# Gate and up products of the first feed-forward layer joined to 512 columns in all blocks, and a reordered layer-norm mean in the conv layer

### Which function is being tuned?

```python
def rms_norm(x, g):
    xf = x.astype(jnp.float32)
    y = xf * lax.rsqrt(jnp.mean(xf * xf, axis=-1, keepdims=True) + EPS)
    return (y * g.astype(jnp.float32)).astype(x.dtype)
...
def mixer_ab(h, w_in, sgu_g, sgu_b, sgu_w, sgu_bias, q_g, k_g, w_out):
...
    return jnp.concatenate([a_out, b_out], axis=-1) @ w_out

def mixer_cd(h, w_in, conv_c_w, conv_c_b, c_ln_g, c_ln_b, conv_d_w, w_out):
    proj = h @ w_in
    c = proj[..., :C_WIDTH] * jax.nn.sigmoid(proj[..., C_WIDTH:2 * C_WIDTH])
    c = causal_depthwise_conv(c, conv_c_w) + conv_c_b.astype(c.dtype)
    c = jax.nn.silu(layer_norm(c, c_ln_g, c_ln_b))
    gate_b, gate_c, hv = jnp.split(proj[..., 2 * C_WIDTH:], 3, axis=-1)
    d = gate_b * causal_depthwise_conv(gate_c * hv, conv_d_w)
    return jnp.concatenate([c, d], axis=-1) @ w_out

def swiglu(h, w_gate, w_up, w_down):
    return (jax.nn.silu(h @ w_gate) * (h @ w_up)) @ w_down
...
    for layer in range(DEPTH):
        i = layer // 2
        if layer % 2 == 0:
            h = rms_norm(x, ab_norm_g[i])
            x = x + mixer_ab(h, ab_w_in[i], sgu_norm_g[i], sgu_norm_b[i], sgu_w[i], sgu_bias[i],
                             q_norm_g[i], k_norm_g[i], ab_w_out[i])
        else:
            h = rms_norm(x, cd_norm_g[i])
            x = x + mixer_cd(h, cd_w_in[i], conv_c_w[i], conv_c_b[i], c_ln_g[i], c_ln_b[i],
                             conv_d_w[i], cd_w_out[i])
        h = rms_norm(x, ffn_norm_g[layer])
        x = x + swiglu(h, ffn_w_gate[layer], ffn_w_up[layer], ffn_w_down[layer])
```

### Which lines change?

The gate and up products of the first two blocks of the first feed-forward layer take both weights in one product of 512 columns (256 of gate, 256 of up), as the third block did with 384. The first block runs group by group over all eight chunks, and its chunks' slots are marked free together, after the last group; the second and the third block run pair by pair, and each pair of chunks is marked free after its products. SiLU and the multiplication follow group by group. The physical places of the first twelve slots are permuted, so that a gate chunk and its up chunk have an ascending distance. In the conv layer the bias is added in two halves, the mean of the convolution is formed ahead of the residual products and of a transposition, and two of the three taps of the short convolution go from GpSimd to VectorE. At the start six warm-up products more are issued (2 to 6, and 2 to 4). In the cut diff, names of semaphores that only shift their counts are left out.

```diff
-    return (11, 8, 0, 1, 3, 10, 5, 2, 7, 4, 9, 6)[s] if s < RING else s
+    return (11, 10, 0, 1, 2, 3, 5, 4, 7, 6, 9, 8)[s] if s < RING else s
...
 for _j in range(len(F0_BLOCKS)):
-    if F0_BLOCKS[_j] < F0_WIDE:
-        for _i, (_g, _u) in enumerate(zip(C_F0_GATE[_j], C_F0_UP[_j])):
-            FULL[_g] = FULL[_u] = ("pair_used", _i + 1)
-    else:
-        FULL[C_F0_GATE[_j][-1]] = ("gate_done", _j + 1)
-        FULL[C_F0_UP[_j][-1]] = ("up_done", _j + 1)
+    for _i, (_g, _u) in enumerate(zip(C_F0_GATE[_j], C_F0_UP[_j])):
+        FULL[_g] = FULL[_u] = ("group_done", 3 * _j + 3) if _j == 0 or _i == 3 else ("pair_used", 3 * _j - 2 + _i)
 for _j in range(9):
...
         F0_BANKS = ((3, 6, 7), (0, 1, 2), (3, 6, 7))
-        def f0_at(b, up, r):
-            if F0_BLOCKS[b] < F0_WIDE:
-                return F0_BANKS[b][r], XW * up
-            one, both, two = F0_BANKS[b]
-            if r == GROUPS - 1:
-                return both, XW * up
-            return (two if up else one), XW * r
...
+        def d_product(engine, to, d):
+            w = vecs[:, V_DW:V_DW + 4 * D_TAPS].rearrange("p (i d) -> p i d", d=D_TAPS)[:, :, d:d + 1]
+            return engine.tensor_tensor(to, yT[:, :, HALO - 2 + d:HALO - 2 + d + OWN], w.to_broadcast([P, 4, OWN]), ALU.mult)
         @block.gpsimd
...
             pool.wait_ge(yT_ready, 1)
-            for d in range(D_TAPS):
-                w = vecs[:, V_DW:V_DW + 4 * D_TAPS].rearrange("p (i d) -> p i d", d=D_TAPS)[:, :, d:d + 1]
-                ins = pool.tensor_tensor((d_acc if d == 0 else d_tap), yT[:, :, HALO - 2 + d:HALO - 2 + d + OWN],
-                                         w.to_broadcast([P, 4, OWN]), ALU.mult)
-                if d > 0:
-                    step(ins)
-                    ins = pool.tensor_tensor(d_acc, d_acc, d_tap, ALU.add)
-                if d < D_TAPS - 1:
-                    step(ins)
-            ins.then_inc(d_ready, 1)
+            d_product(pool, d_last, D_TAPS - 1).then_inc(d_ready, 1)
...
             def silu(b):
-                if F0_BLOCKS[b] == F0_WIDE:
-                    act.wait_ge(gate_done, b + 1)
-                else:
-                    act.wait_ge(pair_used, KD // 2)
                 act.wait_ge(norm_ready, 1)
                 if b >= 1:
                     act.wait_ge(h_ready, b)
-                for r in (2, 0, 1):
-                    bank, at = f0_at(b, 0, r)
-                    act.activation(sil_wide[:, XW * r:XW * (r + 1)], ps[:, bank, at:at + XW], ACT.Silu,
+                for r in range(GROUPS):
+                    act.wait_ge(group_done, GROUPS * b + r + 1)
+                    act.activation(sil_wide[:, XW * r:XW * (r + 1)], ps[:, F0_BANKS[b][r], 0:XW], ACT.Silu,
                                    scale=rstd[:, R_F0 + r:R_F0 + r + 1]).then_inc(silu_done, 1)
...
             pe.wait_ge(xT_loaded[0], 16)
-            warm(2)
+            warm(6)
             pe.wait_ge(piece_loaded[0], 16)
-            warm(2)
+            warm(4)
...
-            def f0_quads(b, up, r, c, k, first, last):
-                bank, at = f0_at(b, up, r)
+            def f0_quads(b, r, k):
+                gate, up = raw(C_F0_GATE[b][k // 2]), raw(C_F0_UP[b][k // 2])
                 n = F0_BLOCKS[b] // COLS
-                w = raw(c).rearrange("p (k j n) -> p k j n", k=2, j=COLS)
-                return quads(bank, at, n, xT_g, k, r, lambda j: w[:, k % 2, j, :], first, last, XW - n)
-            def gate_by_group():
+                both = ps[:, F0_BANKS[b][r], :].rearrange("p (e n) -> p e n", e=2)
+                for j in range(COLS):
+                    at = j % 2 * (XW - n)
+                    w = bass.AP(gate.tensor, gate.offset + (k % 2 * COLS + j) * n,
+                                [gate.ap[0], [up.offset - gate.offset, 2], [1, n]])
+                    ins = pe.matmul(both[G * j:G * (j + 1), :, at:at + n], xT_g[:, k, G * r:G * (r + 1)], w, start=k == 0,
+                                    stop=k == KD - 1, skip_group_check=True)
+                if k == KD - 1:
+                    ins.then_inc(group_done, 1)
+                return ins
+            def first_by_group():
...
                     pe.wait_ge(xT_ready, r + 1)
                     for k in range(KD):
-                        c = C_F0_GATE[0][k // 2]
                         if r == 0 and k % 2 == 0:
-                            pe.wait_ge(*raw_ready(c))
-                        ins = f0_quads(0, 0, r, c, k, k == 0 and r != 1, k == KD - 1)
-                        if r == GROUPS - 1 and k % 2 == 1 and k < KD - 1:
-                            ins.then_inc(chunk_done, 1)
+                            pe.wait_ge(*raw_ready(C_F0_GATE[0][k // 2]))
+                            pe.wait_ge(*raw_ready(C_F0_UP[0][k // 2]))
+                        f0_quads(0, r, k)
                     if r == 0:
                         turn_x(TR_X1, 0, GROUPS - 1)
                     elif r == 1:
                         mean_squares(0)
-                ins.then_inc(gate_done, 1)
-            def gate_or_up0(b, up):
-                chunks = (C_F0_UP if up else C_F0_GATE)[b]
-                for i, c in enumerate(chunks):
-                    pe.wait_ge(*raw_ready(c))
-                    for r in range(GROUPS):
-                        if up and i == 0 and r == GROUPS - 1:
-                            pe.wait_ge(silu_done, GROUPS * b + 1)
-                        for k in range(2 * i, 2 * i + 2):
-                            ins = f0_quads(b, up, r, c, k, k == 0 and (r == 0 or r == 2 and not up), k == KD - 1)
-                    if i < len(chunks) - 1:
-                        ins.then_inc(chunk_done, 1)
-                return ins
...
-                gate, up = raw(C_F0_GATE[b][i]), raw(C_F0_UP[b][i])
                 pe.wait_ge(*raw_ready(C_F0_GATE[b][i]))
                 pe.wait_ge(*raw_ready(C_F0_UP[b][i]))
-                n = F0_BLOCKS[b] // COLS
                 for r in range(GROUPS):
-                    both = ps[:, F0_BANKS[b][r], :].rearrange("p (e n) -> p e n", e=2)
                     for k in range(2 * i, 2 * i + 2):
-                        for j in range(COLS):
-                            at = j % 2 * (XW - n)
-                            w = bass.AP(gate.tensor, gate.offset + (k % 2 * COLS + j) * n,
-                                        [gate.ap[0], [up.offset - gate.offset, 2], [1, n]])
-                            ins = pe.matmul(both[G * j:G * (j + 1), :, at:at + n], xT_g[:, k, G * r:G * (r + 1)], w, start=k == 0,
-                                            stop=k == KD - 1, skip_group_check=True)
-                ins.then_inc(pair_used, 1)
+                        ins = f0_quads(b, r, k)
+                if i < KD // 2 - 1:
+                    ins.then_inc(pair_used, 1)
...
-            gate_by_group()
-            gate_or_up0(0, 1).then_inc(up_done, 1)
-            gate_or_up0(1, 0).then_inc(gate_done, 1)
-            turn_hidden(0)
-            gate_or_up0(1, 1).then_inc(up_done, 1)
-            pe.wait_ge(h_ready, 1)
-            for i in range(KD // 2):
-                gate_and_up0(2, i)
-                if i == 0:
-                    turn_hidden(1)
+            first_by_group()
+            pe.wait_ge(norm_ready, 1)
+            for b in (1, 2):
+                if b == 2:
+                    pe.wait_ge(h_ready, 1)
+                for i in range(KD // 2):
+                    gate_and_up0(b, i)
+                    if i == 0:
+                        turn_hidden(b - 1)
             for c in range(NF // 2 - 1):
...
+            pe.wait_ge(conv_done, 1)
+            average(c_acc, MEAN).then_inc(mean_done, 1)
+            turn(TR_GB, sil[:, 0, 0:2 * P], P, (gb_ready, 1))
             for n in range(2):
                 for e in range(2):
...
                         pe.matmul(ps[at:at + G, X3[n], 0:XH], ident[:, G * (2 * e + n):G * (2 * e + n + 1)], xres[:, r + 1, :],
                                   start=True, stop=False, skip_group_check=True)
-            turn(TR_GB, sil[:, 0, 0:2 * P], P, (gb_ready, 1))
-            pe.wait_ge(conv_done, 1)
-            average(c_acc, MEAN).then_inc(mean_done, 1)
             pe.wait_ge(csq_ready, 1)
...
                 wide = F0_BLOCKS[b] == F0_WIDE
-                if wide:
-                    v.wait_ge(up_done, b + 1)
-                v.wait_ge(silu_done, GROUPS * (b + 1))
                 if b >= 1:
                     v.wait_ge(tr_done, TR_H0 + 2 * b)
-                _, both, two = F0_BANKS[b]
-                pair_r, last_r = slice(0, 2 * XW), slice(2 * XW, 3 * XW)
-                if wide:
-                    v.tensor_tensor(h_wide[:, pair_r], ps[:, two, 0:2 * XW], sil_wide[:, pair_r], ALU.mult)
-                    ins = v.tensor_tensor(h_wide[:, last_r], ps[:, both, XW:2 * XW], sil_wide[:, last_r], ALU.mult)
-                else:
-                    for r in range(GROUPS):
-                        rc = slice(XW * r, XW * (r + 1))
```

(39 more changed lines are left out.)

### Where does the old version spend its time?

One profiled execution on the slowest core, in us unless ns is written; L12 is line 12 of the kernel. 1 busy time (PEld: TensorE's weight loads), 2 busy tenths in 40 slices (PEclk: granted clock), 3 DMA queues, 4 the chain that ended last, 5 costly groups with the idle time before them and its releaser, 6 DMA issues.

```text
span 388.4 us, 8977 instructions; the slowest of 8 cores (383.6 to 388.4 us)
## 1 busy us (share of the span) xinstructions
PE 369.7 (95%) x3957; PEld 235.4 (61%) x3957; DVE 129.2 (33%) x308; ACT 108.7 (28%) x235; POOL 53.7 (14%) x85
## 2 busy tenths in 40 slices
PE   5999989999999999999999999999999899999865
PEld 5998789933687578887556554566556563334211
DVE  1896893280493553221211010200238622000000
ACT  2773822521453644231210200110318320011000
POOL 1020293035075000000000000000009400000000
PEclk9899999999999999999999999999999989999999
DMA  7999999707999999993989999999999999999993
GB/s 142 266 333 284 303 346 324 291 22 208 306 350 338 337 332 338 313 339 119 286 251 290 344 343 332 343 338 343 337 345 296 347 329 333 347 348 338 342 316 121
DMA packets 22054, 116.12 MB, mean 299 GB/s; under 512 B 3392, under 2 KB 4640, under 8 KB 11392
## 3 DMA queue, kind: packets, MB, share of 16 engines
q1 hardware_dynamic: 21728, 115.20, 90.8%
q10 hardware_dynamic: 288, 0.36, 0.3%
HBM read 115.29 MB, written 0.26 MB: 298 GB/s over the span
## 4 chain that ended last, share of the span: by engine, by line
PE 74%; DMA 11%; DVE 8%; ACT 2%; POOL 1%; issue 1%; POOLq 0%; SPq 0%; DVEq 0%; ACTq 0%
PE ps L1262 32%; DMA slots<-w_all 11%; PE ps L1507 10%; PE ps L1210 6%; PE ps L1469 4%; PE ps L1015 4%; PE ps L1026 4%; PE ps L1017 3%; PE ps L1016 3%; PE ps L1228 3%; DVE w_lo L1673 2%; PE ps L1539 1%; DVE tiles L1709 1%; DVE st_m L1679 1%; PE ps L1178 1%
## 5 line engine op out<-in xcount | busy, mean ns | idle before, releaser
L1262 PE MATMUL ps<-slots,xT_g 128*32 128x256 f32 x1152 | 63.8, 380 | 0.3 <-DVE xT_g L1895 0.3
L1262 PEld LDWEIGHTS ps<-slots,xT_g 128*32 128x32 f32 x1152 | 36.6, 110 | 24.8 <-issue 0.8
L1015 PE MATMUL ps<-w_hi,xg 128*128 128x512 f32 (+1 forms) x108 | 44.1, 408 | 1.2 <-DVE w_lo L1673 1.2
L1017 PE MATMUL ps<-w_lo,xg 128*128 128x512 f32 (+1 forms) x108 | 42.7, 395 | 0.0
L1016 PE MATMUL ps<-w_hi,xg 128*128 128x512 f32 (+1 forms) x108 | 42.6, 395 | 0.0
L1507 PE MATMUL ps<-slots,x3T 128*64 128x512 f32 (+1 forms) x192 | 38.8, 559 | 0.0
L679 POOL TENSOR_TENSOR taps_pool<-cT,vecs 128x992 f32<-128x992 f32 x4 | 10.6, 2666 | 167.2 <-ACT cT L970 167.2
L1262 PE MATMUL ps<-slots,cat 128*32 128x512 f32 (+1 forms) x384 | 32.4, 487 | 0.0
L1015 PEld LDWEIGHTS ps<-w_hi,xg 128*128 128x128 f32 (+1 forms) x108 | 27.2, 252 | 3.6 <-DVE w_lo L1673 1.5
L1262 PE MATMUL ps<-slots,hT 128*32 128x256 f32 x528 | 29.1, 379 | 0.0
L1017 PEld LDWEIGHTS ps<-w_lo,xg 128*128 128x128 f32 (+1 forms) x108 | 27.2, 252 | 2.4
(11 more groups left out here) (176 smaller groups left out, 400.2 us busy)
## 6 DMA issues: line engine op xcount, KB each, us to landing
slots<-w_all SPq DMA_DIRECT2D x83, 1024.0 KB, 19.6
slots<-w_all SPq DMA_DIRECT2D x16, 768.0 KB, 18.2
slots<-w_all SPq DMA_DIRECT2D x18, 512.0 KB, 18.8
xT<-xT_d SPq DMA_DIRECT2D x8, 256.0 KB, 8.7
slots<-w_all SPq DMA_DIRECT2D x8, 256.0 KB, 9.6
v<-rows_d SPq DMA_DIRECT2D x1, 512.0 KB, 11.6
xres<-xres_d SPq DMA_DIRECT2D x4, 96.0 KB, 19.1
xn<-sguw_d SPq DMA_DIRECT2D x1, 288.0 KB, 14.0
```

The costliest lines, as they stand in the source:

```text
L1015: pe.matmul(o, x_hi, hi, start=first, stop=False)
L1017: return pe.matmul(o, x_hi, lo, start=False, stop=last)
L1262: ins = pe.matmul(o, x[:, k, G * r:G * (r + 1)], columns_of(j), start=first, stop=last, skip_group_check=True)
```

### How long did it take before?

| | |
|---|---|
| time, median of 2 runs | 389.91 us (389.11 to 390.72) |
| time of the profiled execution | 390.16 us |
| its span on the slowest core | 388.4 us (cores 383.6 to 388.4) |
| TensorE busy | 369.7 us (95%) |
| VectorE, ScalarE, GpSimd busy | 129.2, 108.7, 53.7 us |
| moved by DMA | 116.12 MB, mean 299 GB/s |
| DMA share of 176 to 180, 180 to 184, 184 to 188 us | 0.10, 0.42, 1.00 |
| DMA rate of 180 to 184, 184 to 188, 188 to 192, 192 to 196 us | 109, 273, 304, 294 GB/s |
| granted clock of TensorE, 0 to 12 us and 12 to 60 us | 0.88 and 0.99 |
| one conv-layer stretch, 300 to 316 us: TensorE busy, DMA rate | 14.37 us, 334 GB/s |

### Did it help?

The kernel now needs 3.0% more time.

The changed kernel takes 402.05 us (median of 11 runs, 400.58 to 403.52), the kernel before 390.53 us (median of 10 runs taken with them). The ratio is 1.0301, with a 95% interval of 1.0278 to 1.0325: 11.7 us longer (the two medians differ by 11.5 us). The profiled execution took 403.06 us, with a span of 401.3 us on its slowest core, core 5.

The account below looks back on a forecast made before the run. The prediction took the weight stream to bound the kernel's end. About 11 us lost to an empty queue and its restart, with nothing caught up later, added to 389.9 us gave 401 us, range 396.5 to 404 us.

Parts of the forecast that it names:

- the stream of weights bounds the end: End of the kernel: 36.58 us of waits on chunk loads from 344.96 us; stream time lost around 200 us isn't regained.
- the longer products save almost nothing: Gate and up products, about 7.2 us a group: time per column stays, at best 1 us off over two blocks.
- 13 us without loads: First block's third group: all eight slots come free at about 209 us, so the queue stands empty some 13 us.
- 9.8 us of stream: Loads lost from 196 us to the release at about 209 us: 3.3 MB at 340 GB/s, 9.8 us.
- 1 us for the restart: After the empty queue, at about 209 us: the stream must start up again, about 1 us.
- the conv layer's new order and the taps on VectorE: Conv layer: its shorter chain and the work moved to VectorE lie where loads are the limit.
- the warm-up: Start of the kernel: the additional warm-up products are worth 0.3 us at most.
- The forecast's rival: At 196 us: stream slow for another reason, 340 GB/s once rested; loss some 5 us, time 394; within 2%: chance 0.10.

### Why was the prediction right?

The main cause: the change marks the eight weight slots of the first feed-forward layer's first block free together, after the last of three groups of rows, at about 209 us, where before they came free one by one from 196 us. The weight stream, which bounds the end of the kernel, therefore stands still for some 13 us. With this release alone put into the kernel before, and every product left as it was, the kernel took 402.79 us against 390.22 us, as long as the changed kernel (402.05 us) within the intervals of the ratios.

The steps of the prediction, one by one:

- It said that the stream of weights bounds the end, so that what the stream loses at 200 us is not given back. Right. In the kernel before, the chain of waits ended in 36.58 us on chunk loads; in the changed kernel in 63.06 us, with the last products 12.9 us later (394.48 against 381.58 us, on the slowest core of each profiled execution). Between 216 and 345 us the rate was 336 GB/s before and 333 GB/s after on these cores (336 and 335 in the mean over all), at a DMA share of 1.00: nothing was caught up. The loss follows the time of the release. With the changed kernel's slots freed in pairs within the third group, the first 5.3 us earlier, it took 396.86 us; with the second and third group run together and the first pair freed 10.5 us earlier, 392.88 us; with the first block put back as it was, 390.82 us. And it follows what the stream moved: from 196 to 216 us the mean over the cores was 299 GB/s in the kernel before and 245, 192 and 112 GB/s in the kernels that took 392.88, 396.86 and 402.05 us. What they moved less in these 20 us is 3.2, 6.4 and 11.1 us of stream at 336 GB/s; by their ratios they were 2.6, 6.8 and 11.7 us longer.
- It said that the longer products save almost nothing, at best 1 us. Right. One group's gate and up products took 7.00 us as 64 records of 512 columns, 109 ns a record; before, 448 records of 256 columns took 24.31 us, 54 ns a record (the row below, from the chain of the kernel before). The time goes by columns here, so half as many products take as long. From the first block's start to the mean of squares behind the down projection it was 97.9 us before and 97.7 us after, on nearly every core: 0.2 us saved.

```profile
195.01 24.31 PE ps L1262 x448
```

- It added up 13 us without loads as 9.8 us of stream, and 1 us for the restart, to 11 us. The release at about 209 us and the empty queue from 196 us came as forecast. The size is a little short: measured 11.7 us (a ratio of 1.0278 to 1.0325). The 9.8 us (3.3 MB at 340 GB/s, which is 9.7) came from one core, whose stream moved less than most in that window. Over all cores the kernel before moved 234 to 360 GB/s from 196 to 209 us, 289 GB/s in the mean, and the changed one 1 to 49, 17 in the mean. The difference, 13 us x 272 GB/s = 3.5 MB, is 10.5 us at 336 GB/s. The 1 us for the restart was an estimate without a row behind it. From 209 to 216 us the changed kernel moved 290 GB/s in the mean and the kernel before 319, which is 0.6 us more, and from 216 to 345 us 335 against 336, some 0.5 us; no run took the restart by itself.
- It said that the conv layer's new order and the taps on VectorE lie where loads are the limit, and so give nothing at the end. That held, and they are worth next to nothing even on TensorE. From the mean of squares ahead of the conv layer to the one behind it TensorE took 37.30 to 37.31 us on the four cores of the kernel before whose granted clock stayed at 1.00, and 37.26 to 37.27 us on the five such cores of the changed kernel: 0.04 us. What TensorE waits for has changed, though. Before, its output products waited for the short convolution on GpSimd (first rows, core 5 of the kernel before). After, they follow the mean, which waits for the convolution's last sum, and that sum came later by about 0.75 us, behind the added half of the bias; the output products began about 0.2 us sooner (23.75 us behind the mean of squares, not 23.97) and lost most of this again, 0.11 us of it in a wait (second rows, core 0 of the changed kernel).

```profile
303.43 0.63 POOL xT_g L685
...
306.29 0.77 POOLq L231
...
307.08 0.62 DVE ccat L1996 x4
...
307.84 6.35 PE ps L1507 x56
```

```profile
302.38 0.42 DVE c_acc L1927
...
302.85 1.10 PE ps L1522 x8
...
306.22 3.60 PE ps L1466 x32
309.82 0.11 issue
309.93 2.81 PE ps L1466 x24
```

- It put the warm-up at 0.3 us at most. On TensorE this was too small; at the end no gain was seen. From 8 to 12 us the granted clock was 0.50 to 0.67 on seven of the eight cores before, and 1.00 on five and 0.73 to 0.81 on three after. The stretch from the first product with weights to the first block's start fell from 178.0 to 177.2 us in the mean over the cores. The trace with the late release alone, which has the old warm-up, has 177.8 us, and the three others with the new one 177.3 to 177.6 us, so that over all six traces the gain is about 0.5 us. With the first block put back and all other parts kept, warm-up included, the kernel took 390.82 us, a ratio of 1.0030 (0.9993 to 1.0067). Why the shorter head is not seen in that time was not isolated.

The forecast's rival, that the stream at 196 us was slow for a reason of its own and would run faster when rested, did not come true. On the slowest core the first full stages after the hole had 299 and 285 GB/s, and over all cores the mean from 209 to 216 us was 290 GB/s, against 319 GB/s in the kernel before at the same time.

The warm-up's effect on the clock, in the stages from 8 to 12 us of core 4 of the kernel before and of core 0 of the changed one (the last three columns are the granted clock, the DMA share and GB/s):

```profile
8.00:12.00 4.00, 3.44 (x11) 2.76 (x12) 2.05 (x3) 2.42 (x4) 0.00 (x0) 0.50 1.02 348
```

```profile
8.00:12.00 4.00, 3.92 (x15) 3.66 (x16) 2.84 (x5) 2.97 (x5) 0.00 (x0) 1.00 1.02 339
```

The Trainium skill ("DMA: Bandwidth & Descriptors", Specifications) gives about 358 GB/s as the limit of a core's reads from its outer memory, half of what two cores share. The 333 to 336 GB/s of the steady stretch lie a little under it, so the trace agrees that a stream at this rate has little in reserve to make up a hole.

### What carries over to other kernels?

Where the end is bound by a weight stream through a ring of slots, ask of every reordering of the products first when it marks the slots free, and what the queue can do until then; a loop that goes over all chunks once for each group of rows holds every chunk until its last round. Merging gate and up products cost TensorE nothing here (0.2 us saved), but running the merged loop group by group held eight chunks for up to 13 us more, and the stream never made that up; running only the first group alone and the others pair by pair gave back 9.2 us of it. No form of the merged first block that was tried was faster than the kernel before. A saving on an engine that later waits for the stream has nowhere to show; the two of this change, 0.2 us of products and 0.04 us in the conv layer, would have been too small to see in any case.

### What did the runs show of the hardware?

The granted clock falls in the conv layer on some cores and not on others, in both kernels alike: over 300 to 316 us it was 0.79 to 0.89 on four of the eight cores before and 0.79 on three after, and 1.00 on the rest. Within each kernel TensorE ran the same instructions ahead of it on all cores, short products with waits of 0.4 to 1.4 us among them, from 300 to 305 us on by core. From 308 to 312 us core 7 of the kernel before and core 5 of the changed one stood so:

```profile
308.00:312.00 4.00, 3.81 (x25) 2.88 (x25) 3.33 (x16) 1.01 (x2) 0.19 (x1) 0.68 1.01 344
```

```profile
308.00:312.00 4.00, 4.00 (x38) 2.90 (x39) 2.83 (x13) 0.91 (x2) 0.00 (x0) 1.00 1.00 305
```

A core with the lower clock needed 38.6 to 40.3 us for the stretch that takes 37.3 us at full clock. So the 1.6 us by which core 5 of the changed kernel leaves the conv layer sooner than core 7 of the kernel before (the last turn at 318.47 against 320.04 us) is no merit of the new order; only cores of like clock may be compared. The wait for weights hides it either way.

For a few microseconds after a hole a core's stream can run well above its steady rate. In the changed kernel, from 208 to 212 us, cores 1 and 6 moved 422 GB/s and core 2 377, while the other five moved 31 to 229, in part because their slots came free later; from 220 to 230 us all eight lay between 308 and 334. Each window is counted from its own core's first instruction, so these rows don't show what the cores moved at the same instant. The rows of cores 1 and 0 for 208 to 212 us:

```profile
208.00:212.00 4.00, 4.00 (x42) 1.45 (x35) 0.00 (x0) 0.00 (x0) 0.00 (x0) 1.00 1.02 422
```

```profile
208.00:212.00 4.00, 4.00 (x39) 1.28 (x32) 0.00 (x0) 0.00 (x0) 0.00 (x0) 1.00 0.78 229
```

The Trainium skill (the same page, "Where 436 GB/s comes from") puts the ceiling of the paths into on-chip memory at 435 GB/s and the outer memory's at 358 GB/s for each of two cores that share it. The 422 GB/s, between the two, and the rates of 308 to 334 once all cores load agree with that; that it is this sharing was not isolated by a run. Whatever its cause, cores differ this much over short windows, and so the loss was better read from the mean over the cores (10.5 us) than from a window of one of them (9.8 us).
